# PEER expert rows: how TensorE and VectorE share the v rows, and how many gathered rows are held

## The chip, the cores and the metric

The kernel runs on one core of a Trainium2 chip. The number is device time in microseconds (us) of one execution. TensorE (PE; its weight loads are PEld) multiplies, VectorE (DVE) and ScalarE (ACT) do elementwise work, GpSimd (POOL) issues the gathers, SyncE (SP) issues the plain loads, and 16 DMA engines move the data.

## The reference, cut to what matters

One decoder layer on 512 tokens of width 1024, all float32: a mixer (latent attention beside retention), cross-attention over 256 memory tokens, and a product-key expert mixer (PEER). The part that matters here is the last one:

```python
def peer_ffn(a, w_pq, sub_keys, u_experts, v_experts):
    ...
    q = (t @ w_pq).reshape(T, PEER_HEADS, 2, PEER_DKEY // 2)
    s = jnp.einsum('thpd,pkd->thpk', q, sub_keys)
    top_s, top_i = lax.top_k(s, PEER_TOPK)            # then the 16 best pairs of 16 x 16
    ...
    expert, gate = i1 * PEER_KEYS + i2, softmax(best_s)
    def one_block(tb, eb, gb):                        # a block is 128 tokens
        u = u_experts[eb]
        act = gelu(einsum('thkd,td->thk', u, tb))
        return einsum('thk,thkd->td', gb * act, v_experts[eb])
```

For each of 512 tokens and 8 expert heads, 16 rows of 1024 floats are fetched from `u_experts` and dotted with the token, and 16 rows of `v_experts` are added up with weights gate times gelu. With blocks of 128 tokens that is 4 blocks x 8 heads = 32 heads (numbered 0 to 31 below, head n belongs to block n // 8), each with 16 u gathers and 16 v gathers of 128 x 1024 floats: 1024 gathers in all.

## The kernel before, in words

**Dense part.** The four blocks go in two groups, blocks 0 and 1, then 2 and 3. A group runs through norm, projections, attention, retention, output product, cross-attention and, last, the expert choice: for each of 8 query products (`pq`, line 569, PE) there is a score product (`ps`, line 789, PE) for each of the two blocks, from which DVE takes the top 16 keys (`choose_keys`, lines 1296 to 1304) and the best 16 pairs (`choose_pairs`, 1309 to 1337). The last DVE step of it writes `expert`, which POOL waits for before it gathers for that head. A softmax over the chosen scores (`soft`, 937) is done by ACT.

**Expert part.** POOL goes through the 32 heads in order: it copies the indices to a stage tile (1557) and issues 16 u gathers and 16 v gathers (1564), each into the next slot of a ring, `rows`, of `ROWS` = 12 slots. Before each it waits until the slot's earlier row has been used, by DVE (semaphore `dve_used`) or PE (`pe_used`). A head is 33 steps:

- steps 0 to 15: DVE multiplies the u row with the token and sums it to one dot (1227; the token sits in PSUM)
- step 16: ACT takes the gelu (912), DVE multiplies with the gate (`pick_w`, 1238)
- steps 17 to 32: v row k. For even k DVE adds weight times row to its sum (1244; the sum is `h_sb`, and from head 24 on a PSUM tile). For odd k ACT builds a diagonal matrix from the weights (`diag`, 919) and PE multiplies it with the row into two PSUM banks, `banks[6]` and `banks[7]` (491). One row on PE is two matmuls of 512 columns in the program and four records in the profile.

After the 8 heads of a block, `take_sum` (1266 to 1269, DVE) waits for all of PE's rows of the block and adds both sums; then `expert_tokens` (1281) puts the next block's tokens into PSUM.

**What sets the order.** Each engine runs its program in a fixed order. `step_plan` spreads the 528 steps of heads 0 to 15 over the places from the choice stage of group 0 to that of group 1, and the 264 steps of heads 16 to 23 over the choice stage of group 1 and what is left of it ("late"). At each place DVE, ACT and PE call `hook`, which runs the steps planned there; PE runs them 5 steps later (`PE_LAG`), except at the end of a block, where it catches up. So between two dense products of PE stand v rows, and PE does the dense product only when those rows are done. In the choice stage three places lie between the score product of a group's first block and that of its second, and one between that and the next query product. Heads 24 to 31 follow with nothing beside them. `diag` has 8 tiles, one for each odd k; ACT waits before tile k until PE has used it in the head before.

POOL (all heads), and the other engines for heads 24 and later, run these steps in hardware loops of `UNROLL` = 3 heads a turn (`in_loops`, 205), with counts kept in registers (`Head.times`). Three heads are 96 rows, a multiple of 12 slots.

The diff touches the functions below.

Of the kernel before, what the change touches and what calls it, by code (L numbers as in the profile page):

```python
# [21 lines left out]
P = 128  # L22
ALU = mybir.AluOpType
# [6 lines left out]
NBLK = SEQ // P  # L30
# [21 lines left out]
DVE_ROWS = TOPK + len(DVE_PICKS)  # L52
PE_ROWS = len(PE_PICKS)
# [132 lines left out]
assert UNROLL * 2 * TOPK % ROWS == 0  # L186
# [3 lines left out]
class Head:  # L190

    def __init__(self, at, turn=0):
        self.at, self.turn = at, turn

    def times(self, per_head, more):

        return self.turn * (UNROLL * per_head) + (self.at * per_head + more)

    def slot(self, row):
        return (self.at * 2 * TOPK + row) % ROWS

    def landed(self, row):

        return self.turn * (16 * UNROLL * 2 * TOPK // ROWS) + 16 * ((self.at * 2 * TOPK + row) // ROWS + 1)


def in_loops(eng, first, last, body):

    turns = (last - first) // UNROLL
    if turns > 1:
        with eng.Fori(0, turns) as turn:
            for u in range(UNROLL):
                body(Head(first + u, turn))
        first += turns * UNROLL
    for n in range(first, last):
        body(Head(n))
# [61 lines left out]
def build_trunk(nc, t, out, consts):  # L280
# [9 lines left out]
    with ExitStack() as ctx:  # L290
# [30 lines left out]
        diag = sb("diag", [P, PE_ROWS, P])  # L321
# [141 lines left out]
        def _(pe):  # L463
# [17 lines left out]
            def expert_step(head, step, start=False, stop=False):  # L481

                k = step - TOPK - 1
                if k not in PE_PICKS:
                    return
                nth_pick = PE_PICKS.index(k)
                s = head.slot(TOPK + k)
                pe.wait_ge(diag_ready, head.times(PE_ROWS, nth_pick + 1))
                pe.wait_ge(row_in[s], head.landed(TOPK + k))
                for i in range(2):  # L490
                    ins = pe.matmul(banks[SUM_BANK + i][:, :], diag[:, nth_pick, :],  # L491
                                    rows[:, s, i * 512:(i + 1) * 512], start=start, stop=stop)
                ins.then_inc(pe_used, 1)
# [4 lines left out]
            def experts(steps):  # L498
                for at_step in steps:
                    n, step = divmod(at_step, HEAD_STEPS)  # L500
                    start = n % PH == 0 and step == TOPK + 1 + PE_PICKS[0]
                    if start and n:
                        pe.wait_ge(sum_taken.sem, n // PH)
                    expert_step(Head(n), step, start, n % PH == PH - 1 and step == 2 * TOPK)
# [294 lines left out]
            for b in GROUPS[-1]:  # L799
                if loop_from >= (b + 1) * PH:  # L800
                    continue
                first, last = max(loop_from, b * PH), (b + 1) * PH - 1
                if first % PH == 0:

                    experts(range(first * HEAD_STEPS, (first + 1) * HEAD_STEPS))
                    first += 1

                def head_steps(head):
                    for step in range(HEAD_STEPS):
                        expert_step(head, step)  # L810

                in_loops(pe, first, last, head_steps)
                experts(range(last * HEAD_STEPS, (last + 1) * HEAD_STEPS))
# [51 lines left out]
        def _(act):  # L865
# [41 lines left out]
            def expert_step(head, step):  # L907

                k = step - TOPK - 1
                if step == TOPK:  # L910
                    act.wait_ge(dve_used, head.times(DVE_ROWS, DVE_ROWS + TOPK))
                    nc.scalar.activation(acts[:, :], dots[:, :], ACT.Gelu).then_inc(gelu_ready, 1)  # L912
                    act.wait_ge(gelu_ready, head.times(1, 1))
                    act.wait_ge(weights_ready, head.times(1, 1))
                elif k in PE_PICKS:
                    nth_pick = PE_PICKS.index(k)
# [23 lines left out]
            def hook(g):  # L940

                for at_step in plan[(g, place[0])]:
                    n, step = divmod(at_step, HEAD_STEPS)
                    expert_step(Head(n), step)
# [195 lines left out]
            def head_steps(head):  # L1140
                for step in range(HEAD_STEPS):
                    expert_step(head, step)
# [5 lines left out]
            in_loops(act, loop_from, FINAL_FROM, head_steps)  # L1148
            for b in range(NBLK - 1):
                final_root(b)  # L1150
            in_loops(act, FINAL_FROM, NBLK * PH, head_steps)
# [4 lines left out]
        def _(dve):  # L1156
# [64 lines left out]
            def expert_step(head, b, step):  # L1221

                sums = h_psum if b * PH >= loop_from else h_sb[:, b, :]
                if step < TOPK:
                    s = head.slot(step)
                    dve.wait_ge(row_in[s], head.landed(step))
# [3 lines left out]
                elif step == TOPK:  # L1230
                    dve.wait_ge(gelu_ready, head.times(1, 1))
                    if not (isinstance(head.turn, int) and head.at == 0):
                        dve.wait_ge(diag_ready, head.times(PE_ROWS, 0))
                    if isinstance(head.turn, int):
                        g_n = gate[:, head.at, :]
                    else:
                        g_n = gate[:, bass.ds(head.times(1, 0), 1), :].rearrange("p a k -> p (a k)")
                    nc.vector.tensor_tensor(pick_w[:, :], acts[:, :], g_n, ALU.mult).then_inc(weights_ready, 1)  # L1238
                    dve.wait_ge(weights_ready, head.times(1, 1))
                elif step - TOPK - 1 in DVE_PICKS:  # L1240
                    k = step - TOPK - 1
                    s = head.slot(TOPK + k)
                    dve.wait_ge(row_in[s], head.landed(TOPK + k))
                    nc.vector.scalar_tensor_tensor(sums, rows[:, s, :], pick_w[:, k:k + 1], sums,  # L1244
                                                   ALU.mult, ALU.add).then_inc(dve_used, 1)
                    dve.wait_ge(dve_used, head.times(DVE_ROWS, DVE_ROWS + TOPK + DVE_PICKS.index(k) + 1))
# [3 lines left out]
            def hook(g):  # L1250

                for at_step in plan[(g, place[0])]:
# [3 lines left out]
                    expert_step(Head(n), n // PH, step)  # L1256
# [5 lines left out]
            def take_sum(b):  # L1262

                dve.wait_ge(pe_used, PE_ROWS + (b + 1) * PH * PE_ROWS)
# [75 lines left out]
            dve.sem_inc(dve_used, DVE_ROWS)  # L1340
            dve.sem_inc(pe_used, PE_ROWS)
# [174 lines left out]
            for b in GROUPS[-1]:  # L1516
                if b * PH >= loop_from:
                    expert_tokens(b)

                def head_steps(head):  # L1520
                    for step in range(HEAD_STEPS):
                        expert_step(head, b, step)

                if b < NBLK - 1:
                    in_loops(dve, max(loop_from, b * PH), (b + 1) * PH, head_steps)
                else:
                    in_loops(dve, b * PH, FINAL_FROM, head_steps)

                    dve.wait_ge(g_rows_in, 32)
                    for done in range(b):  # L1530
                        final_norm(done)
                    in_loops(dve, FINAL_FROM, NBLK * PH, head_steps)
# [5 lines left out]
        def _(pool):  # L1538
            def slot_free(head, row):

                at, old = divmod(head.at * 2 * TOPK + row - ROWS, 2 * TOPK)
                before = Head(at, head.turn)
                if old < TOPK:
# [67 lines left out]
```

## Time and profile before

| what | us |
|---|---|
| median of 3 runs (lowest, highest) | 1986.22 (1984.43, 1986.83) |
| profiled execution: its own time | 1983.79 |
| profiled execution: span of the profile | 1981.5 |
| PE busy, share of the span | 1244.2, 63% |
| DVE busy | 1416.4, 71% |
| ACT busy | 372.6, 19% |
| POOL busy | 1027.2, 52% |
| DMA, moved | 621.92 MB, mean 314 GB/s |

The first gather is issued at 379.6 us, the last at 1962.5 us, and the program ends 19 us later, after the last additions and the last norm. Shares over the whole span hide that the stages differ: the section with rows has the busy time by stage. A DVE or PE row of the timeline that begins with a start time gives the start, the duration, the engine, the line and the shapes; in brackets stands how long the engine idled before it and what ended that.

### The profile page before, as it was taken

Reading aid. Unit: us, or ns where it says so; the run is one execution under the profiler, and the core shown is the slowest. Engines: PE = TensorE matmul, PEld = TensorE weight load, DVE = VectorE, ACT = ScalarE, POOL = GpSimd, SP = SyncE. Lnnn points to the kernel's source line nnn. Section 1 sums busy time; section 2 is a strip of 40 time slices with the busy share of each in tenths; the row PEclk is TensorE's granted clock in tenths of the full one; section 3 lists DMA queues with packets and bytes.
Section 4 is the critical chain, followed back from the end, with each engine's and each line's share of the span. In section 5 each row is a group of like instructions: output and inputs, shape, how many; then the busy total and the mean of one; then the engine's idle time right before and its main releaser. Section 6 shows DMA issues by size and latency. Waiting matters only on the chain. (4 is left out here: it accounts for less than half of the span.)

```text
span 1981.5 us, 17791 instructions
## 1 busy us (share of the span) xinstructions
PE 1244.2 (63%) x4342; PEld 813.2 (41%) x4342; DVE 1416.4 (71%) x3046; ACT 372.6 (19%) x916; POOL 1027.2 (52%) x1092
## 2 busy tenths in 40 slices
PE   7799889745538567887668786465545333335443
PEld 6588678623315233555445554243322111111111
DVE  1213412599898898778776767899989998776676
ACT  4421121211112332222112202011011110010101
POOL 0000000265465556745566665667667666777774
PEclk9899899967768878889788898687777666767776
DMA  6232222599888889999999999899999999999997
GB/s 215 89 137 90 107 107 107 193 354 350 295 323 302 307 291 413 368 351 344 355 385 372 407 358 418 332 363 358 353 333 371 352 338 383 406 404 403 394 416 313
DMA packets 165981, 621.92 MB, mean 314 GB/s; under 512 B 23184, under 2 KB 23440, under 8 KB 156944
## 3 DMA queue, kind: packets, MB, share of 16 engines
q0 software_dynamic: 147456, 536.94, 70.8%
q1 hardware_dynamic: 18448, 84.06, 11.1%
q8 instruction: 35, 0.57, 0.1%
q14 instruction: 42, 0.34, 0.0%
HBM read 618.83 MB, written 2.10 MB: 313 GB/s over the span
## 5 line engine op out<-in xcount | busy, mean ns | idle before, releaser
L491 PE MATMUL psum<-rows,diag 128*128 128x512 f32 x1024 | 543.2, 683 | 546.4 <-ACT diag L919 410.8
L1564 POOL DMA_INDIRECT rows<-in_v_experts,stage_v x512 | 505.1, 986 | 300.2 <-issue 113.8
L1227 DVE CUSTOM_DVE_ANT_0 rows<-rows,psum 128x1024 f32<-128x1024 f32 x512 | 601.9, 1218 | 45.8 <-DMA rows<-in_u_experts,stage_u 39.3
L1564 POOL DMA_INDIRECT rows<-in_u_experts,stage_u x512 | 503.6, 984 | 249.4 <-issue 119.9
L491 PEld LDWEIGHTS psum<-rows,diag 128*128 128x128 f32 x1024 | 215.5, 220 | 840.2 <-ACT diag L919 365.7
L1244 DVE SCALAR_TENSOR_TENSOR h_sb<-rows,pick_w,h_sb 128x1024 f32<-128x1024 f32 x192 | 247.0, 1286 | 35.3 <-DMA rows<-in_v_experts,stage_v 28.4
L1557 POOL COPY stage_u<-expert 128x16 uint32 (+1 forms) x32 | 11.7, 365 | 386.4 <-DVE expert L1337 386.2
L569 PE MATMUL psum<-a_t,w_ring 128*128 128x256 f32 x768 | 172.1, 384 | 4.8 <-DVE a_t L1192 4.8
L569 PEld LDWEIGHTS psum<-a_t,w_ring 128*128 128x128 f32 x768 | 147.6, 193 | 29.0 <-issue 9.7
L555 PE MATMUL psum<-w_ring,a_t 128*128 128x256 f32 (+1 forms) x704 | 150.5, 375 | 3.5 <-DVE a_t L1192 3.2
L555 PEld LDWEIGHTS psum<-w_ring,a_t 128*128 128x128 f32 x704 | 131.6, 192 | 23.6 <-issue 7.5
L1244 DVE SCALAR_TENSOR_TENSOR psum<-rows,pick_w,psum 128x1024 f32<-128x1024 f32 x64 | 82.5, 1289 | 62.0 <-DMA rows<-in_v_experts,stage_v 61.3
L874 ACT ACTIVATE scratch<-psum 128x256 f32<-128x256 f32 (+4 forms) x108 | 46.9, 434 | 365.3 <-PE psum L569 191.4
L691 PE MATMUL psum<-w_ring,a_t 128*128 128x256 f32 x512 | 114.1, 383 | 0.0
L691 PEld LDWEIGHTS psum<-w_ring,a_t 128*128 128x128 f32 x512 | 97.7, 193 | 14.5 <-issue 1.9
L919 ACT ACTIVATE diag<-cst,pick_w 128x128 f32<-128x128 f32 x256 | 82.5, 390 | 17.5 <-DVE pick_w L1238 5.5
L912 ACT ACTIVATE acts<-dots 128x16 f32<-128x16 f32 x32 | 6.9, 216 | 344.0 <-DVE dots L1227 343.7
L912 ACT ACT_TABLE_LOAD x26 | 33.4, 1283 | 192.6 <-DVE dots L1227 192.3
L937 ACT ACTIVATE soft<-best,small 128x16 f32<-128x16 f32 x32 | 9.8, 308 | 288.5 <-DVE best L1316 288.4
L520 PE MATMUL psum<-cst,mix 128*128 128x128 f32 x160 | 31.1, 371 | 50.4 <-DVE mix L1175 29.8
L1216 DVE TENSOR_TENSOR h_sb<-h_sb,psum 128x256 f32<-128x256 f32 x32 | 13.5, 421 | 61.7 <-PE psum L555 61.0
L520 PEld LDWEIGHTS psum<-cst,mix 128*128 128x128 f32 x160 | 27.1, 196 | 56.2 <-DVE mix L1175 22.9
(149 smaller groups left out, 1232.6 us busy)
## 6 DMA issues: line engine op xcount, KB each, us to landing
w_ring<-in_w SPq DMA_DIRECT2D x70, 1024.0 KB, 6.8
rows<-in_u_experts,stage_u POOLq DMA_INDIRECT x512, 6.2
rows<-in_v_experts,stage_v POOLq DMA_INDIRECT x512, 6.2
w_ring<-in_w SPq DMA_DIRECT2D x4, 576.0 KB, 4.5
h_sb<-in_x SPq DMA_DIRECT2D x4, 512.0 KB, 5.9
out<-h_sb SPq DMA_DIRECT2D x4, 512.0 KB, 6.3
w_ring<-in_w SPq DMA_DIRECT2D x2, 640.0 KB, 9.0
rows<-in_mem SPq DMA_DIRECT2D x2, 512.0 KB, 14.2
```

The lines of the kernel that those rows point to most:

```text
L491: ins = pe.matmul(banks[SUM_BANK + i][:, :], diag[:, nth_pick, :], rows[:, s, i * 512:(i + 1) * 512], start=start, stop=stop)
L520: ins = pe.transpose(tl.ap[0:rows_out, i * P:(i + 1) * P], src(i), ident)
L555: ins = pe.matmul(tl.ap[:, 0:width], a_t[:, c, j * P:(j + 1) * P], w[:, c, 0:width], start=c == 0, stop=c == DC - 1)
L569: ins = pe.matmul(tl.ap[:, 0:len(blocks) * P], w[:, c, i * P:(i + 1) * P], a_t[:, c, 0:len(blocks) * P], start=c == 0, stop=c == DC - 1)
L691: ins = pe.matmul(tl.ap[:, half * CW:(half + 1) * CW], a_t[:, c, j * P:(j + 1) * P], w[:, c, :], start=c == 0, stop=c == DC - 1)
L874: nc.scalar.activation(dst, src, ACT.Copy).then_inc(tl.free[0], 1)
L912: nc.scalar.activation(acts[:, :], dots[:, :], ACT.Gelu).then_inc(gelu_ready, 1)
L919: nc.scalar.activation(diag[:, nth_pick, :], ident, ACT.Copy, scale=pick_w[:, k:k + 1])\
L1216: last_read(nc.vector.tensor_tensor(hb, hb, tl.ap[:, 0:CW], ALU.add), tl)
L1227: nc.vector.tensor_tensor_reduce(out=rows[:, s, :], in0=rows[:, s, :], in1=t_psum, scale=1.0, scalar=0.0, op0=ALU.mult, op1=ALU.add, accum ...
L1244: nc.vector.scalar_tensor_tensor(sums, rows[:, s, :], pick_w[:, k:k + 1], sums, ALU.mult, ALU.add).then_inc(dve_used, 1)
L1564: nc.gpsimd.indirect_dma_start(rows[:, s, :], None, table[0], bass.IndirectOffsetOnAxis(ap=stage[:, k:k + 1], axis=0)).then_inc(row_in[s], 16)
```

## The change

Four edits. (1) `PE_SHARE` gives, by head, how many of the 16 v rows PE adds: 12 in heads 0 to 6 and 15 to 23, 8 elsewhere. With 12, DVE has rows k = 0, 4, 8, 12 and PE the others; with 8 it is as before. (2) The ring has 13 slots in place of 12. (3) `diag` stays at 8 tiles (`DIAGS`), used in turn over all PE rows: ACT's 9th diagonal of a head waits for PE's first row of that head. (4) Since 96 is no multiple of 13, the hardware loops go; all heads are written out on all engines, with constants in place of register arithmetic.

```diff
-ROWS = 12
-UNROLL = 3
+ROWS = 13
...
-DVE_PICKS = [k for k in range(TOPK) if k % 2 == 0]
-PE_PICKS = [k for k in range(TOPK) if k not in DVE_PICKS]
+PE_SHARE = (12,12,12,12,12,12,12,8,8,8,8,8,8,8,8,12,12,12,12,12,12,12,12,12,8,8,8,8,8,8,8,8)
+DVE_PICKS = [[i * TOPK // (TOPK - n) for i in range(TOPK - n)] for n in PE_SHARE]
+PE_PICKS = [[k for k in range(TOPK) if k not in picks] for picks in DVE_PICKS]
+DIAGS = 8
...
+def slot_of(head, row):
+    return (head * 2 * TOPK + row) % ROWS
+def landed(head, row):
+    return 16 * ((head * 2 * TOPK + row) // ROWS + 1)
+def dve_done(head, row):
+    own = row + 1 if row < TOPK else TOPK + DVE_PICKS[head].index(row - TOPK) + 1
+    return sum(TOPK + len(picks) for picks in DVE_PICKS[:head]) + own
+def pe_before(head):
+    return sum(len(picks) for picks in PE_PICKS[:head])
+def pe_done(head, k):
+    return pe_before(head) + PE_PICKS[head].index(k) + 1
...
             # PE, expert_step
-                if k not in PE_PICKS:
+                if k not in PE_PICKS[head]:
...
-                nth_pick = PE_PICKS.index(k)
-                s = head.slot(TOPK + k)
-                pe.wait_ge(diag_ready, head.times(PE_ROWS, nth_pick + 1))
-                pe.wait_ge(row_in[s], head.landed(TOPK + k))
+                s = slot_of(head, TOPK + k)
+                turn_no = pe_done(head, k)
+                pe.wait_ge(diag_ready, turn_no)
+                pe.wait_ge(row_in[s], landed(head, TOPK + k))
...
             # ACT, expert_step
-                    act.wait_ge(pe_used, head.times(PE_ROWS, nth_pick + 1))
-                    nc.scalar.activation(diag[:, nth_pick, :], ident, ACT.Copy, scale=pick_w[:, k:k + 1])\
-                        .then_inc(diag_ready, 1)
+                    turn_no = pe_done(head, k)
+                    if turn_no > DIAGS:
+                        act.wait_ge(pe_used, turn_no - DIAGS)
+                    nc.scalar.activation(diag[:, (turn_no - 1) % DIAGS, :], ident, ACT.Copy,
+                                         scale=pick_w[:, k:k + 1]).then_inc(diag_ready, 1)
...
             # DVE, expert_step
-                elif step - TOPK - 1 in DVE_PICKS:
+                elif step - TOPK - 1 in DVE_PICKS[head]:
...
             # POOL
-                at, old = divmod(head.at * 2 * TOPK + row - ROWS, 2 * TOPK)
...
+                old_head, old = divmod(head * 2 * TOPK + row - ROWS, 2 * TOPK)
+                if old_head < 0:
+                    return
+                if old < TOPK or old - TOPK in DVE_PICKS[old_head]:
+                    pool.wait_ge(dve_used, dve_done(old_head, old))
+                else:
+                    pool.wait_ge(pe_used, pe_done(old_head, old - TOPK))
...
-            in_loops(pool, 0, NBLK * PH, chosen_gathers)
+            for head in range(NBLK * PH):
+                pool.wait_ge(expert_ready.sem, head + 1)
+                gathers(head)
```

The order on PE in the choice stage of group 1, from the query product ahead of head 17's v rows to a score product behind head 18's. First before the change; L491 is v rows (two matmuls a row), L569 a query product, L789 a score product:

```order
352 L491 MATMUL psum<-rows,diag 128x512 x16
353 L789 MATMUL psum<-sk,scratch 128x128 x2
354 L569 MATMUL psum<-a_t,w_ring 128x256 x16
355 L789 MATMUL psum<-sk,scratch 128x128 x2
356 L491 MATMUL psum<-rows,diag 128x512 x8
357 L789 MATMUL psum<-sk,scratch 128x128 x2
358 L491 MATMUL psum<-rows,diag 128x512 x6
359 L569 MATMUL psum<-a_t,w_ring 128x256 x16
360 L789 MATMUL psum<-sk,scratch 128x128 x2
361 L491 MATMUL psum<-rows,diag 128x512 x2
```

The same place on PE after the change, where the lines are L481, L559 and L779:

```order
352 L481 MATMUL psum<-rows,diag 128x512 x24
353 L779 MATMUL psum<-sk,scratch 128x128 x2
354 L559 MATMUL psum<-a_t,w_ring 128x256 x16
355 L779 MATMUL psum<-sk,scratch 128x128 x2
356 L481 MATMUL psum<-rows,diag 128x512 x12
357 L779 MATMUL psum<-sk,scratch 128x128 x2
358 L481 MATMUL psum<-rows,diag 128x512 x10
359 L559 MATMUL psum<-a_t,w_ring 128x256 x16
360 L779 MATMUL psum<-sk,scratch 128x128 x2
361 L481 MATMUL psum<-rows,diag 128x512 x2
```

Ahead of the score product in row 353 now stand 12 rows in place of 8; ahead of those in rows 357 and 360 stand 6 and 11 rows of head 18 in place of 4 and 7.

DVE at the end of head 18's v steps, before (L1244 is a v row on DVE, L1296 to L1304 take keys from a score product, L1227 is a u row of head 19, here two lines each):

```order
1627 L1337 SCALAR_TENSOR_TENSOR expert<-picked 128x16
1628 L1244 SCALAR_TENSOR_TENSOR h_sb<-rows,pick_w,h_sb 128x1024 x3
1629 L1296 MAX key_s<-psum 128x8 x2
1630 L1298 MATCH_REPLACE scratch<-key_s,psum 128x128 x2
1631 L1300 MAX key_s<-scratch 128x8 x2
1632 L1302 MAX_INDEX key_i<-key_s,scratch 128x8 x2
1633 L1303 MAX_INDEX key_i<-key_s,psum 128x8
1634 L1304 MAX_INDEX key_i<-key_s,psum 128x8
1635 L1244 SCALAR_TENSOR_TENSOR h_sb<-rows,pick_w,h_sb 128x1024
1636 L1227 ISA rows,dots<-rows,psum 128x1024
```

The same place on DVE after the change:

```order
1623 L1311 SCALAR_TENSOR_TENSOR expert<-picked 128x16
1624 L1218 SCALAR_TENSOR_TENSOR h_sb<-rows,pick_w,h_sb 128x1024 x2
1625 L1270 MAX key_s<-psum 128x8 x2
1626 L1272 MATCH_REPLACE scratch<-key_s,psum 128x128 x2
1627 L1274 MAX key_s<-scratch 128x8 x2
1628 L1276 MAX_INDEX key_i<-key_s,scratch 128x8 x2
1629 L1277 MAX_INDEX key_i<-key_s,psum 128x8
1630 L1278 MAX_INDEX key_i<-key_s,psum 128x8
1631 L1204 ISA rows,dots<-rows,psum 128x1024
```

Two of the four v rows that stood here are gone from DVE; the score products that it waits for stand where they stood.

## Rows read from the trace of the kernel before

**Rows 1.** Windows: stretch, length, busy by engine, clock, DMA share, GB/s.
```profile
416.00:799.60 383.60, 232.83 (x730) 136.61 (x730) 344.26 (x848) 86.78 (x211) 222.59 (x234) 0.78 0.88 326
799.60:1222.00 422.40, 329.88 (x1217) 227.94 (x1218) 304.39 (x530) 86.51 (x199) 265.24 (x277) 0.89 0.95 371
1222.00:1662.00 440.00, 205.43 (x565) 111.40 (x563) 404.15 (x953) 59.93 (x145) 291.25 (x305) 0.73 0.94 353
1662.00:1981.50 319.50, 138.27 (x256) 52.26 (x256) 228.96 (x306) 31.87 (x87) 221.16 (x245) 0.72 0.98 390
```

**Rows 2.** Groups: line, shapes, count | busy, mean ns | idle before.
```profile
L1227 DVE CUSTOM_DVE_ANT_0 rows<-rows,psum 128x1024 f32<-128x1024 f32 x512 | 601.9, 1218 | 45.8 <-DMA rows<-in_u_experts,stage_u 39.3 <-DVE h_sb L1216 0.6 <-DVE mix L1484 0.4
L491 PE MATMUL psum<-rows,diag 128*128 128x512 f32 x1024 | 543.2, 683 | 546.4 <-ACT diag L919 410.8 <-DMA rows<-in_v_experts,stage_v 135.5
L1244 DVE SCALAR_TENSOR_TENSOR h_sb<-rows,pick_w,h_sb 128x1024 f32<-128x1024 f32 x192 | 247.0, 1286 | 35.3 <-DMA rows<-in_v_experts,stage_v 28.4
```

**Rows 3.** Timeline of POOL: within a turn, at a new turn, after the loop.
```profile
1733.79 0.96 POOL L1564 DMA_INDIRECT rows<-in_v_experts,stage_v  x1 [0.88 <-POOL stage_v L1557]
...
1754.50 0.96 POOL L1564 DMA_INDIRECT rows<-in_u_experts,stage_u  x1 [0.91 <-DVE psum L1244]
1755.76 0.94 POOL L1564 DMA_INDIRECT rows<-in_u_experts,stage_u  x1 [0.30 <-issue]
...
1907.61 0.94 POOL L1564 DMA_INDIRECT rows<-in_v_experts,stage_v  x1 [0.30 <-issue]
```

**Rows 4.** Waits from 416 to 1662: who waited for whom, total, times, longest.
```profile
PE psum L491 <- ACT diag L919: 334.6, 33, 32.5
...
POOL rows L1564 <- PE psum L491: 106.5, 65, 11.6
...
DVE h_sb L1244 <- DMA rows<-in_v_experts,stage_v: 28.4, 21, 3.1
...
DVE rows L1227 <- DMA rows<-in_u_experts,stage_u: 22.2, 21, 4.2
...
DVE key_s L1296 <- PE psum L789: 18.4, 6, 5.2
```

**Rows 5.** Timeline of PE, then DVE, in head 18's v steps.
```profile
1386.26 5.32 PE L491 MATMUL psum<-rows,diag 128*128 128x512 f32 x12
1391.41 7.07 PE L569 MATMUL psum<-a_t,w_ring 128*128 128x256 f32 x32
1398.32 0.61 PE L789 MATMUL psum<-sk,scratch 128*128 128x128 f32 x4
...
1399.78 0.49 DVE L1296 MAX8 key_s<-psum 128x8 f32<-128x128 f32 x2
```

**Rows 6.** Timeline of PE, then DVE, in head 0's v steps.
```profile
416.54 9.77 PE L491 MATMUL psum<-rows,diag 128*128 128x512 f32 x16 [22.33 <-ACT diag L919]
431.82 5.52 PE L491 MATMUL psum<-rows,diag 128*128 128x512 f32 x8 [5.51 <-ACT diag L919]
...
441.06 7.07 PE L569 MATMUL psum<-a_t,w_ring 128*128 128x256 f32 x32
447.96 1.05 PE L789 MATMUL psum<-sk,scratch 128*128 128x128 f32 x8
...
448.61 0.50 DVE L1296 MAX8 key_s<-psum 128x8 f32<-128x128 f32 x2 [0.97 <-PE psum L789]
```

**Rows 7.** Timeline of PE in head 21's v steps.
```profile
1516.15 6.07 PE L491 MATMUL psum<-rows,diag 128*128 128x512 f32 x8 [20.09 <-ACT diag L919]
1523.00 10.77 PE L491 MATMUL psum<-rows,diag 128*128 128x512 f32 x24 [0.77 <-ACT diag L919]
```

**Rows 8.** Timeline of PE, then DVE, at the end of block 2.
```profile
1622.84 10.57 PE L491 MATMUL psum<-rows,diag 128*128 128x512 f32 x24 [1.20 <-ACT diag L919]
...
1638.74 1.41 DVE L1269 TENSOR_TENSOR h_sb<-h_sb,psum 128x512 f32<-128x512 f32 x2
```

**Rows 9.** Timeline of DVE at head 15's end, where it waits for a score product.
```profile
1247.86 0.50 DVE L1296 MAX8 key_s<-psum 128x8 f32<-128x128 f32 x2 [3.78 <-PE psum L789]
```

More of the change, by code:

```diff
@@ L185 @@
 LATE = (0, 1, 2, 3, 5, 7, 9, 11)
-assert UNROLL * 2 * TOPK % ROWS == 0
 assert all(len(g) == 2 for g in GROUPS)
[L190 to L218, printed above, removed]
+def slot_of(head, row):
[9 more added lines that the diff above has]
+    return pe_before(head) + PE_PICKS[head].index(k) + 1
 def places_of(g):
@@ L320, in build_trunk @@
         stage_v = sb("stage_v", [P, TOPK], U32)
[L321 removed]
+        diag = sb("diag", [P, DIAGS, P])
         dots = sb("dots", [P, TOPK])
@@ L798, in _ @@
             experts(later)
[L799 to L813, printed above, removed]
+            experts(range(loop_from * HEAD_STEPS, NBLK * PH * HEAD_STEPS))
         @block.sync
@@ L943, in hook @@
                     n, step = divmod(at_step, HEAD_STEPS)
-                    expert_step(Head(n), step)
+                    expert_step(n, step)
                 if (g, place[0]) in late:
@@ L1138, in _, with heads @@
                 hook(len(GROUPS) - 1)
-            def head_steps(head):
-                for step in range(HEAD_STEPS):
-                    expert_step(head, step)
+            def heads(first, last):
+                for n in range(first, last):
+                    for step in range(HEAD_STEPS):
+                        expert_step(n, step)
             def final_root(b):
@@ L1230, in expert_step @@
                 elif step == TOPK:
[L1231 to L1239, printed above, removed]
[L1240 removed]
+                    dve.wait_ge(gelu_ready, head + 1)
+                    if head:
+                        dve.wait_ge(diag_ready, pe_before(head))
+                    nc.vector.tensor_tensor(pick_w[:, :], acts[:, :], gate[:, head, :], ALU.mult)\
+                        .then_inc(weights_ready, 1)
+                    dve.wait_ge(weights_ready, head + 1)
+                elif step - TOPK - 1 in DVE_PICKS[head]:
                     k = step - TOPK - 1
[L1242 to L1243 removed]
+                    s = slot_of(head, TOPK + k)
+                    dve.wait_ge(row_in[s], landed(head, TOPK + k))
                     nc.vector.scalar_tensor_tensor(sums, rows[:, s, :], pick_w[:, k:k + 1], sums,
                                                    ALU.mult, ALU.add).then_inc(dve_used, 1)
[L1246 removed]
+                    dve.wait_ge(dve_used, dve_done(head, TOPK + k))
             place = [0]
@@ L1255, in hook @@
                         expert_tokens(n // PH)
-                    expert_step(Head(n), n // PH, step)
+                    expert_step(n, n // PH, step)
                 if (g, place[0]) in late:
@@ L1514, in _, with heads @@
                 hook(len(GROUPS) - 1)
[L1516 to L1520, printed above, removed]
+            def heads(first, last):
+                for n in range(first, last):
                     for step in range(HEAD_STEPS):
[L1522 to L1532, printed above, removed]
+                        expert_step(n, n // PH, step)
+            expert_tokens(NBLK - 1)
+            heads(loop_from, FINAL_FROM)
+            dve.wait_ge(g_rows_in, 32)
+            for done in range(NBLK - 1):
+                final_norm(done)
+            heads(FINAL_FROM, NBLK * PH)
             take_sum(NBLK - 1)
```

46 lines of the change are left out of this document (15 added, 31 removed).

## The prediction, made before the changed kernel was run

> **What bounds the kernel now.** I read the windows by stage first. Between 416.0 and 799.6 us the v rows of heads 0 to 6 and the u rows of heads 1 to 7 are used, 54.8 us a head, with DVE busy 344 of 384 us; from 1222 to 1662 us nine heads (v rows of 15 to 23) take 48.9 us each, with DVE busy 404 of 440 [rows 1]. These are the heads whose split changes. Between them (heads 7 to 14) DVE is busy 304 of 422 us and PE 330: there the dense chain through PE counts. In the tail no engine is full, but the DMA share is 0.98 [rows 1] and POOL issues a gather every 0.94 + 0.30 = 1.24 us [rows 3]. A head of 32 gathers with two stage copies (0.21 us and a gap 0.6 us longer) takes 32 x 1.24 + 2 x 0.8 = 41.3 us. That is the floor of a head: below it no shift of work helps, and the eight tail heads sit on it.
>
> The waits come next. In the stretch with dense work PE waits 335 us for a diagonal, so it looks free; but DVE waits 18.4 us in six places for a score product, POOL 106.5 us for slots whose row waits for PE, and DVE 28.4 + 22.2 = 50.6 us for rows to land [rows 4]. Free time on PE lies mostly before `pick_w`, when DVE is at its u rows and PE has nothing it may add. The question is what PE does after `pick_w`.
>
> **The change: the work that moves.** 16 heads x 4 rows = 64 rows leave DVE: 64 x 1.286 = 82.3 us [rows 2], 5.1 us a head. PE gets them at 5.32 / 3 = 1.77 us a row when it runs without a gap [rows 5], but 9.77 us for the first four after a long wait [rows 6], 6.07 us for the first two in another head [rows 7]. The mean is 543.2 / 256 = 2.12 us [rows 2], so PE gets 64 x 2.12 = 136 us. A PE row costs more than the DVE row it replaces. I take 1.88 for an added row, a little above, since not each follows at once, and 9.8 + 8 x 1.88 = 24.8 us for 12 rows after `pick_w`; DVE needs 4 x 1.3 = 5 us for its four and some 9 us of expert choice beside them.
>
> **Where the gain arrives in full.** Where no dense product of PE that DVE needs stands behind the added rows, DVE keeps its 5.2 us (5.1 and a wait on its own semaphore for each row). Head 21: PE adds its eight rows in 6.07 + 0.77 + 10.77 us [rows 7] with nothing else; four more end at about 25 us. The slot of the last v row is then free, three more gathers (3.7 us), about 6 us to land and 2 us to the next `pick_w` make 37, under the 44.9 us that DVE will need. So -5.2. Head 22 likewise. In head 4 PE is ahead of DVE with the attention scores by more than the added rows: -5.0. In head 17 the 12 rows end 2 us after DVE comes for the product behind them: -3.2. Together -18.6 us.
>
> **Where it is eaten.** The order shows the places: DVE stands at a score product, PE must first do all rows that are planned 5 steps or more back. In head 18, 7 rows become 11 ahead of the second product. In the trace that part of PE is without a gap: rows, product 7.07 us, score product done at 1398.32 + 0.61 = 1398.9, and DVE uses it at 1399.8 [rows 5]. With 4 x 1.88 = 7.5 us more it is done at 1406.4, though DVE could be there at 1399.8 - 5.2 = 1394.6: +6.6 us against before, where -5.2 was there to be had. Head 16: two added rows ahead of a product that DVE waits for already, less one v row behind it: +2.3. Head 6: the same with an attention score: +2.6. Together +11.5.
>
> **Where both about cancel.** Head 0: before, PE does 4 rows in 9.77 us and idles 5.51 us for a diagonal, because ACT has to wait for DVE's choice [rows 6]. With six rows in the first part that idle time is filled, and DVE's choice comes 2.6 us earlier. 0.5 + 24.8 + score 0.6 + product 7.1 + score 0.6 = 33.6 us after `pick_w` (416.0), against 32.6 in the trace (448.61) [rows 6]: +1.0. By the same sum: head 1 -0.3, 2 +0.3, 3 -1.0, 5 +1.0, 19 +0.6, 20 +0.2. Head 15, where DVE waits 3.78 us already [rows 9]: +1.8. Head 23: PE's last row ends 1633.4, DVE comes for the sum at 1638.7 [rows 8]; with four more rows and the 1.20 us gap filled PE ends 1639.5, so +0.8. Together +4.4. Sum of the split: -18.6 + 11.5 + 4.4 = -2.7 us, of 82 removed. Bounds, since slacks of 1 to 5 us decide in a dozen places: -60 and +25, the rivals (a) and (b).
>
> **The 13th slot.** DVE's 50.6 us of waits for rows [rows 4] lie in 12 stretches of up to 11.9 us, ten of them in heads 7 to 14, and they begin where POOL stood at a slot that PE had not freed. One more slot shortens a stretch by up to one row, 1.2 us: at most 14 us. Where the dense chain waits for PE rather than DVE nothing is gained. I take half, -7 us; bounds 0 and -14 (a loss is excluded: each gather waits for an earlier row than before, and no other wait is added). In the tail no gather waits for a slot, so 0.
>
> **Diagonals, ACT.** 64 more; the tail's 64 take under 32 us, all that ACT does there, and ACT is busy 60 and 87 us of 440 and 384 where they come [rows 1]; ACT's 9th to 12th wait for PE's first to fourth row, done by 10 us after `pick_w`, before the plan asks for them. 0; bounds 0 and +1.5 us a head where the attention's exponentials stand behind them (three heads, +5).
>
> **Unrolled code.** The gather is 1.24 us in a loop and the same behind it, and the first gather of a new turn has a gap of 0.91 us, where the one behind the other stage copy has 0.88 [rows 3]. The register work is hidden behind the issue. 0. Bounds: -1 (ten turns), and up to +8 us if POOL's longer program makes it pause now and then in the tail, where nothing hides it. The Trainium skill (Runtime: NRT & Kernel Launch, Instruction fetch mechanics) says that a taken branch outside the fetched pages stalls on fetching its target, and that kernels therefore prefer full unrolling; by that rule the loops cost something that now goes. The row at a turn shows no such stall on POOL.
>
> **The sum.** -2.7 - 7 = -9.7 us against the profiled execution's 1983.8 us (span 1981.5 and 2.3 around it) gives 1974.1. The median shown is 2.4 us above that execution; so 1976.5 us.
>
> **Rivals.** (a) DVE's time is kept. DVE is 90 and 92% busy in both windows [rows 1]; if the places where DVE meets PE move along with it, 82 us go, less what the gather floor takes (48.9 - 5.1 = 43.8 a head is still above 41.3) and the first seven heads' own waits: about -60, 1926 us. For: PE's 335 us of waits. Against: those waits lie before `pick_w`, and the part of PE in head 18 has no gap to fill [rows 5]. The Trainium skill (Perfetto Trace Analysis, Optimizing Scalar/DVE Operations) speaks for it, in that work of a saturated DVE may be given to another engine. (b) Slower: PE is late everywhere. The idle time that I fill (3 to 5.5 us in seven of the heads that cancel) may stay, because the diagonals still come late or because PE's rows behind a wait run at 3.0 us each, as the first two of head 21 do [rows 7]. Then these heads cost about 3.5 us more each, +25 in all: 1986.2 - 9.7 + 25 = 2002 us. It decides from the point where 12 rows take 28 us or more after `pick_w`. (c) Nothing tells: the split sums to -2 and the ring only moves waits, 1984 us. (d) The loops cost more than the turn's row shows, on all four engines: with as much as 1 us for each of POOL's ten turns the forecast falls by 10, to 1966.5 us.
>
> **Chances.** Forecast (own range 1964 to 1990) 0.52; (a) 0.13; (b) 0.22; (c) 0.10; (d) 0.03. A measurement here tells 0.2%, 4 us, from no change: faster means under 1982.2. The forecast gives 0.35 faster, 0.11 same, 0.06 slower; (a) 0.13 faster; (b) 0.02 same, 0.20 slower; (c) 0.01, 0.07, 0.02; (d) 0.02, 0.01, 0. Together 0.51, 0.21, 0.28. The range leaves out (a) and a little above (b): 1950 to 2004.
>
> **What would show it.** Per step: L1244 on `h_sb` 128 times in place of 192, PE's row matmuls still 1024 + 256 records; in head 18 a wait of DVE (keys from a score product) of about 12 us that was none; DVE's waits for score products up from 18 us to some 50; heads 21 and 22 about 45 us apart; DVE's waits for landing rows down from 50.6 to 40 or less; tail heads still 41.3 us and 1.24 us a gather. The prediction is wrong if DVE's waits for PE stay near 18 us (then (a)), if PE's 12 rows take over 28 us (then (b)), or if a gap of POOL that nothing ends shows up again and again.

## The result, and the profile after

| | us |
|---|---|
| before, median of 4 runs (lowest, highest) | 1985.33 (1982.96, 1986.83) |
| after, median of 4 runs | 1958.08 (1957.52, 1958.67) |
| ratio, 95% interval | 0.9871 [0.9851, 0.9891] |
| after, span of the profiled execution | 1956.8 |

The change makes the kernel 27 us faster, 1.3%. The forecast was 1976.5 us, 10 us less than before: the direction was right, and the time lies inside the outer bounds of 1950 to 2004, but it is below the forecast's own range of 1964 to 1990, and the gain was nearly three times as large. So the question is where 17 us more came from.

The windows of the profile after, by the same stages as [rows 1] (stretch, length, busy by engine with its instructions, clock, DMA share, GB/s):

```profile
414.40:786.20 371.80, 266.23 (x842) 151.44 (x842) 308.74 (x820) 94.93 (x239) 220.71 (x235) 0.84 0.91 338
786.20:1202.20 416.00, 331.80 (x1217) 228.53 (x1218) 303.52 (x531) 86.58 (x199) 265.17 (x277) 0.89 0.96 376
1202.20:1640.90 438.70, 261.28 (x709) 137.27 (x707) 359.43 (x918) 71.55 (x181) 280.75 (x306) 0.80 0.94 356
1640.90:1956.80 315.90, 138.49 (x256) 52.56 (x256) 228.89 (x306) 30.59 (x86) 218.57 (x243) 0.73 0.98 393
```

Against [rows 1], heads 0 to 6 became 11.8 us shorter, 7 to 14 6.4, 15 to 23 only 1.3, the tail 3.6, and the start before 416 us 1.6. DVE lost 35.5 and 44.7 us of work in the two stretches with the new split; TensorE's granted clock rose there from 0.78 to 0.84 and from 0.73 to 0.80. The groups that answer to [rows 2], for the whole span:

```profile
L481 PE MATMUL psum<-rows,diag 128*128 128x512 f32 x1280 | 638.6, 654 | 455.2 <-ACT diag L895 364.8 <-DMA rows<-in_v_experts,stage_v 90.3
L1204 DVE CUSTOM_DVE_ANT_0 rows<-rows,psum 128x1024 f32<-128x1024 f32 x512 | 601.3, 1218 | 43.1 <-DMA rows<-in_u_experts,stage_u 37.4 <-DVE h_sb L1193 0.6 <-DVE mix L1456 0.4
L1218 DVE SCALAR_TENSOR_TENSOR h_sb<-rows,pick_w,h_sb 128x1024 f32<-128x1024 f32 x128 | 164.8, 1287 | 30.9 <-DMA rows<-in_v_experts,stage_v 26.4
```

The 64 rows moved as planned (x192 became x128, and 256 more PE records). Against the kernel before they cost PE 638.6 - 543.2 = 95.4 us, 1.49 us each, not the 1.88 that the prediction took. The waits that answer to [rows 4], from 414.4 to 1640.9 us (who waited for whom, total, times, longest):

```profile
PE psum L481 <- ACT diag L895: 251.3, 20, 25.1
...
POOL rows L1526 <- PE psum L481: 137.0, 91, 10.0
...
DVE key_s L1270 <- PE psum L779: 60.2, 12, 11.3
...
DVE h_sb L1218 <- DMA rows<-in_v_experts,stage_v: 26.4, 21, 2.5
DVE rows L1204 <- DMA rows<-in_u_experts,stage_u: 21.0, 15, 3.4
```

DVE's waits for score products went from 18.4 to 60.2 us (the prediction said some 50). Its waits for landing rows were to fall from 50.6 to 40 or less; they stand at 26.4 + 21.0 = 47.4. One hit and one miss, and the experiments show that the miss hides a large effect.

### The profile page after: what moved, and what is told of

Its sections match the earlier page's. It is cut to its first block and busy times, and to the rows that moved or that the text cites. A ratio compares the mean times of both kernels' runs of the same rounds, so it can differ in the third digit from the quotient of the medians.

```text
span 1956.8 us, 17009 instructions
## 1 busy us (share of the span) xinstructions
PE 1334.1 (68%) x4598; PEld 852.9 (44%) x4598; DVE 1335.0 (68%) x2982; ACT 391.3 (20%) x979; POOL 1013.3 (52%) x1092
## 5 line engine op out<-in xcount | busy, mean ns | idle before, releaser
L481 PE MATMUL psum<-rows,diag 128*128 128x512 f32 x1280 | 638.6, 654 | 455.2 <-ACT diag L895 364.8
L1526 POOL DMA_INDIRECT rows<-in_u_experts,stage_u x512 | 495.5, 968 | 269.9 <-issue 115.5
L481 PEld LDWEIGHTS psum<-rows,diag 128*128 128x128 f32 x1280 | 260.9, 211 | 799.8 <-ACT diag L895 412.2
L1519 POOL COPY stage_u<-expert 128x16 uint32<-128x16 uint32 x32 | 9.6, 299 | 383.0 <-DVE expert L1311 382.9
L1218 DVE SCALAR_TENSOR_TENSOR h_sb<-rows,pick_w,h_sb 128x1024 f32<-128x1024 f32 x128 | 164.8, 1287 | 30.9 <-DMA rows<-in_v_experts,stage_v 26.4
L559 PE MATMUL psum<-a_t,w_ring 128*128 128x256 f32 x768 | 172.3, 383 | 4.5 <-DVE a_t L1169 4.5
L559 PEld LDWEIGHTS psum<-a_t,w_ring 128*128 128x128 f32 x768 | 147.3, 193 | 29.3 <-issue 9.5
L895 ACT ACTIVATE diag<-cst,pick_w 128x128 f32<-128x128 f32 x320 | 102.3, 390 | 26.7 <-PE psum L481 10.8
L1270 DVE MAX8 key_s<-psum 128x8 f32<-128x128 f32 x64 | 15.9, 289 | 71.8 <-PE psum L779 71.4
```

The costliest lines, as they stand in the source:

```text
L481: ins = pe.matmul(banks[SUM_BANK + i][:, :], diag[:, (turn_no - 1) % DIAGS, :], rows[:, s, i * 512:(i + 1) * 512], start=start, stop=stop)
L559: ins = pe.matmul(tl.ap[:, 0:len(blocks) * P], w[:, c, i * P:(i + 1) * P], a_t[:, c, 0:len(blocks) * P], start=c == 0, stop=c == DC - 1)
L895: nc.scalar.activation(diag[:, (turn_no - 1) % DIAGS, :], ident, ACT.Copy, scale=pick_w[:, k:k + 1]).then_inc(diag_ready, 1)
L1270: link(nc.vector.max(values[:, p, 0:8], scores[p]), hold=p == 1)
L1526: nc.gpsimd.indirect_dma_start(rows[:, s, :], None, table[0], bass.IndirectOffsetOnAxis(ap=stage[:, k:k + 1], axis=0)).then_inc(row_in[s], 16)
```

## The experiments

A ratio is the kernel's time over that of the kernel before, measured in the same session; the time of the kernel before was 1982.8 to 1985.3 us in the sessions. The table has the lengths of stages, from the end of one `pick_w` to another, in the profile of each kernel:

| stretch | before | no loops | slot only | split only | both (after) |
|---|---|---|---|---|---|
| start | 416.0 | 415.6 | 413.1 | 414.0 | 414.4 |
| heads 0 to 6 | 383.6 | 385.7 | 379.9 | 378.1 | 371.8 |
| heads 7 to 14 | 422.4 | 423.1 | 419.1 | 424.3 | 416.0 |
| heads 15 to 23 | 440.0 | 441.6 | 441.5 | 441.4 | 438.7 |
| tail and end | 319.5 | 319.5 | 317.0 | 319.1 | 316.0 |

Heads 7 to 14, with one and the same work, scatter from 413.7 to 419.1 us over seven profiles with 13 slots; a difference of 2 or 3 us in that stretch says nothing by itself. Each column is one execution, and its sum can be off the kernel's median: the profiled execution without loops took 1987.35 us for a median of 1982.66.

**No loops, nothing else** (`unroll_only`):

```diff
-ROWS = 13
+ROWS = 12
-PE_SHARE = (12,...,12,8,...,8,12,...,12,8,...,8)
+PE_SHARE = (8,...,8)
```

> The changed kernel with 12 slots and 8 rows for TensorE in every head: of the change only the code without loops is left. The whole change took 27.2 us off (1985.3 to 1958.1). Theory S (the split was mis-sized, loops cost nothing): no difference, 1985 us within 3. Theory L (the loops cost about 0.5 to 1 us a turn on some engines; this is what the start and the tail gained, 5 us, and a part of what heads 0 to 6 gained): 1972 to 1979 us, with tail heads at 41.3 us and none of the 2 us pauses of POOL that the kernel before has in two places. Theory R (the 13th slot gives most of it): 1985 us.

Measured: 1982.66 us beside 1982.77 of before, ratio 0.9998 [0.9983, 1.0013]. The loops cost nothing that shows within 3 us, and theory L falls; POOL's two pauses of 2 us, which it expected to go, stayed. The Trainium skill (Runtime: NRT & Kernel Launch, Instruction fetch mechanics) has a taken branch stall when its target is outside the fetched pages; with some ten turns on POOL and more on three engines, no run here shows such a cost.

**Only the slot** (`ring_only`: as the one above, with `ROWS = 13`).

> 13 slots, 8 rows for TensorE in every head, no loops. Theory S: as the kernel without loops and 12 slots, less 7 us that come in heads 7 to 14 only: 1978 us, and heads 0 to 6 as before within 1.5 us. Theory L: 1965 to 1972. Theory R (the slot also helps heads 0 to 6, where the next u rows are asked for earlier): 1965 to 1970 us, with heads 0 to 6 already 8 to 12 us shorter.

Measured: 1968.42 us, ratio 0.9923 [0.9903, 0.9942]: 14.2 us below the kernel without loops, where 7 were forecast. That is theory R's time, but heads 0 to 6 became only 5.8 us shorter (385.7 to 379.9), not 8 to 12.

**Only the split** (`split_only`: the changed kernel with `ROWS = 12`).

> The new split with 12 slots, no loops. Theory S: the 27 us less the slot's 7: 1965 us, heads 0 to 6 about 12 us shorter than before. Theory L: 1985 less the loops' 6 to 13 us, less some 5 of the split: 1967 to 1974. Theory R: 1980 us or above, for without the slot POOL stands at slots that PE now frees 10 us later and DVE then waits for rows. Together with the kernel with only the slot it tells whether the two parts add (sum of their changes against the kernel without loops within 3 us of the whole) or need each other.

Measured: 1980.19 us, ratio 0.9983 [0.9969, 0.9997], 2.5 us below the kernel without loops, as theory R said. The two parts need each other: by their ratios the slot is 15.3 us, the split 3.4, the whole change 25.6. The 6.9 us left over are between 1 and 13 with the three intervals combined. DVE's waits show where it lies. Split only, then slot only, each between the first and the 25th `pick_w`:

```profile
DVE key_s L1270 <- PE psum L779: 56.1, 11, 10.3
DVE rows L1204 <- DMA rows<-in_u_experts,stage_u: 35.9, 29, 6.0
DVE h_sb L1218 <- DMA rows<-in_v_experts,stage_v: 32.0, 25, 3.3
```

```profile
DVE h_sb L1218 <- DMA rows<-in_v_experts,stage_v: 24.2, 21, 2.2
DVE key_s L1270 <- PE psum L779: 18.9, 6, 5.1
...
DVE rows L1204 <- DMA rows<-in_u_experts,stage_u: 9.5, 11, 1.8
```

The split alone raises the waits for rows from 47.3 us (27.0 + 20.3 without loops) to 67.9, because four more slots a head come free only when PE is through; the slot alone lowers them to 33.7; both together end at 47.4. So the slot takes 13.6 us of waits off the old split and 20.5 off the new one. The prediction sized it on waits that were there before the split made more.

**12 rows in heads 0 to 6 only**, 13 slots (`split_front`).

> 13 slots, 12 rows for TensorE in heads 0 to 6 and 8 in all others. Theory S: the gain of heads 0 to 6 is the split's (12 us), heads 15 to 23 sum to -1: 1959 us, as the whole change within 3 us. Theory R or L: heads 0 to 6 gain the same with 8 rows as with 12, so this kernel stands with the one that has only the slot, within 3 us.

Measured: 1963.12 us, ratio 0.9895 [0.9873, 0.9918]. Heads 0 to 6 take 371.8 us, as in the changed kernel, and 379.9 with the slot alone: in the profiles this gain is the split's, 8.1 us, where the prediction's terms for these heads sum to -1.4. The times show less of it: 5.3 us below the kernel with the slot alone, and 5.0 above the changed kernel, so neither theory's 3 us is met.

**12 rows in heads 15 to 23 only** (`split_back`).

> 13 slots, 12 rows for TensorE in heads 15 to 23 only. By the prediction's terms (18 +6.6, 16 +2.3, 15 +1.8, the others negative, -1.3 in sum) and by the profiles (heads 15 to 23 take 441.5 us with 8 rows, 438.7 with 12): 1965 to 1968 us, 0 to 3 less than with the slot alone (1968.4). If a TensorE row at 1.36 us in place of 1.88 told here as well as in heads 0 to 6: 1960 us or below.

Measured: 1967.20 us, ratio 0.9915 [0.9901, 0.9929], 1.2 us below the kernel with the slot alone, and 438.5 us for those heads against 441.5: -3.0, near the forecast of -1.3. The cheaper PE row did not show as a further gain there.

**The cost of an added row, taken half away** (`half_cost`):

```diff
-                for i in range(2):
+                for i in range(1 if k % 2 == 0 else 2):
                     ins = pe.matmul(banks[SUM_BANK + i][:, :], diag[...
```

> The changed kernel, but of the four rows that TensorE has more in heads 0 to 6 and 15 to 23 it adds only the second half of the columns: 64 half rows are left out, so the output lacks them. An added row costs TensorE 1.36 us by the groups (638.6 us with 320 rows, 551.7 with 256), a half 0.68, four in a head 2.7 us. Theory M (what the split gives back is TensorE's time ahead of the score products): 2.7 us less in each of the heads 0, 1, 2, 15, 16, 18, 19, where VectorE waits over 2.7 us for such a product, and up to 2 us in some others: 16 to 24 us less, 1936 to 1942, and VectorE's waits for score products down by as much. Theory K (VectorE waits there for the late diagonals, that is for ScalarE and its own choice, so TensorE's own time is not what counts): less than 5 us off, 1953 us or above.

Measured: 1932.86 us, ratio 0.9730 [0.9696, 0.9764]; the profiled span is 1932.7 us, 24 below the changed kernel's. DVE's waits for score products over the whole span, after and here:

```profile
DVE key_s L1270 <- PE psum L779: 71.4, 13, 11.3
```

```profile
DVE key_s L1270 <- PE psum L779: 56.1, 9, 11.2
```

Head by head the period (from one `pick_w` to the next) fell by 2.0, 2.9, 2.1, 2.3, 4.0 and 1.6 us in 0, 1, 15, 16, 18 and 19 (2.7 expected), not in head 2 (+0.6); elsewhere it went from 3.6 us less (head 23) to 3.0 more (head 21). Theory K falls and theory M holds: PE's own time ahead of what DVE takes from it is what the split gives back. Two things are not as M said. The time is 3 us below its range. And of the fall in DVE's waits for all products of PE up to head 24, 119.5 to 91.1 us, only 15 us are at score products; the rest is mostly at attention scores and outputs and at the sums of blocks. Slots that come free earlier are not the cause: DVE's waits for landing rows stood at 47.4 us and then at 49.9.

**A longer lag** (`lag8`: `PE_LAG = 8` in place of 5).

> The changed kernel with PE_LAG 8 in place of 5: at each place in the order where TensorE gives VectorE something, up to three rows fewer must be added ahead of it. Theory M: two of three in the list are TensorE's, at 1.36 us, so 2 to 4 us less in heads 16 and 18, up to 3 in heads 0, 1, 2, 15 and 19, where a product stands inside the rows, nothing in 17, 20 to 22; less the rows that become free later and then make VectorE wait for landing rows: 5 to 15 us less, 1943 to 1953. Theory K: no gain, or 3 to 10 us slower because slots come free later: 1958 to 1968.

Measured: 1989.50 us, ratio 1.0020 [1.0003, 1.0036]: 31 us slower than the changed kernel, against both theories' numbers. Heads 0 to 2 took 149.3 us in place of 162.6 and heads 15 to 23 432.3 in place of 438.7, as theory M said; but heads 3 and 5 took 32 us more, and heads 7 to 14, which no theory named, 16.6 us more (432.6 for 416.0). The waits in heads 0 to 6 with the longer lag:

```profile
POOL rows L1526 <- PE psum L481: 102.7, 37, 17.7
...
DVE rows L1204 <- DMA rows<-in_u_experts,stage_u: 41.4, 14, 12.3
```

In the changed kernel these were 59.5 (longest 10.0) and 9.0 us. In heads 7 to 14 DVE's waits for u rows went from 6.2 to 38.8 us. Rows put off free their slots late, and the next head's u rows land late. That this tells where dense products stand between PE's rows fits both places, but was not tested by itself.

**12 rows only where they gained** (`tuned`: `PE_SHARE` 12 in heads 0 to 5, 17, 20 to 22, else 8).

> 13 slots; 12 rows for TensorE in heads 0 to 5, 17 and 20 to 22 only, 8 in all others. By the periods of the heads in the profiles, head 6 then is 2.4 us shorter than in the changed kernel, 16 2.4, 18 6.2, 19 0.9, 23 0.2 and 15 0.2 longer: 12 us less, 1946 us, if a head's gain does not depend on its neighbours' split (theory M). If the 12 rows of the neighbours are needed (VectorE that comes earlier only waits in the next head), no more than 5 us less: 1953 us or above.

Measured: 1944.22 us, ratio 0.9786 [0.9754, 0.9817], forecast 1946. Head 18 is back at 47.6 us, 16 at 50.5, 6 at 40.2, and the heads that gained keep most of it (22 all, 21 three of four us). Theory M again.

**With 6 rows in heads 7 to 14** (`tuned_dense`).

> As the kernel before it in this list, and TensorE has 6 rows in place of 8 in heads 7 to 14, where VectorE is busy 324 of 416 us and waits 43 us for TensorE's products. Theory M: two rows less are 2.7 us of TensorE and 2.6 us more of VectorE a head; where VectorE waits for TensorE's products (5 us a head in the mean) about 2 us a head come back, 10 us less than the kernel before it in this list. Against it: rows freed by VectorE later, and its waits for landing rows: then 5 us slower to no difference.

Measured: 1943.03 us, the same ratio: no difference that the times show, though these heads took 408.1 us in its profile against 418.6. Theory M's further 10 us did not come; in the same two profiles heads 0 to 6, with the same work, took 374.0 us against 369.8.

**11 slots** (`slots11`: 8 rows everywhere, no loops).

> 8 rows for TensorE in every head, no loops, 11 slots. What a slot is worth: 12 to 13 slots took 14 us off (1982.7 to 1968.4), and VectorE's waits for landing rows fell from 47 to 33 us between the first and the last head before the tail. Theory E (each slot is worth one gather, 1.24 us, in every stretch in which VectorE comes for a row that landed late, with more stretches the fewer slots there are): 11 slots cost 14 to 25 us more than 12, 1997 to 2008 us, and waits for rows above 60 us. Theory N (the 13th was a lucky one: it moved POOL's 2 us pause out of the tail and let the tail begin one gather further, 3 us, and the rest is in two heads): 11 slots cost under 10 us, 1983 to 1992 us. Either way the tail begins one gather later: its first head 1 us longer.

Measured: 1998.06 us, ratio 1.0065 [1.0051, 1.0079]: inside theory E's times and outside N's. By the ratios it is 13 us more than with 12 slots, one below E's 14 to 25 and above N's 10; the waits for rows are 37.0 + 26.4 = 63.4 us, above 60 as E said. Nearly all of it is in heads 7 to 14 (434.2 us against 423.1; heads 9, 10 and 12 +4.5, +4.7, +3.3). DVE's waits for u rows, from the first to the 25th `pick_w`, with 11 slots:

```profile
DVE rows L1204 <- DMA rows<-in_u_experts,stage_u: 37.0, 34, 5.3
```

They were 20.3 us with 12. The tail's first head is 1 us longer, as expected, and the tail as a whole as long as with 12.

**The lag by head** (`lag_by_head`, from the 12-row choice of `tuned`):

```diff
+LONG_LAG = (0, 1, 2, 18, 19, 20)
-                now = len(later) if ends else max(0, len(later) - PE_LAG)
+                lag = 8 if later and later[-1] // HEAD_STEPS in LONG_LAG else PE_LAG
+                now = len(later) if ends else max(0, len(later) - lag)
```

> 13 slots, 12 rows for TensorE in heads 0 to 5, 17 and 20 to 22 (1944.2 us by itself), and a lag of 8 steps in heads 0 to 2 and 18 to 20, of 5 elsewhere. With 8 everywhere heads 0 to 2 took 149.3 us in place of 162.6 and heads 3 and 5 32 us more. If heads 3 and 5 lose by their own late rows (theory H): 13 us less in heads 0 to 2 and 2 to 4 in 18 to 20, 1927 to 1930 us. If the late rows of heads 0 to 2 are what heads 3 and 5 pay for (theory Q): 1950 us or above.

Measured: 1928.05 us, ratio 0.9717 [0.9700, 0.9734]: theory H. Heads 0 to 2 take 149.2 us, head 3 67.2 and head 5 52.3, so what heads 3 and 5 lost was by their own late rows.

**The same with 6 rows in heads 7 to 14** (`lag_by_head_d`).

> As the kernel before it in this list, with 6 rows in place of 8 for TensorE in heads 7 to 14. In the profiles that made these heads 10 us shorter (408.1 against 418.6), in the times 1 us. If the profile is right: 1918 to 1921 us; if the times are: 1926 to 1929 us.

Measured: 1926.04 us, ratio 0.9705 [0.9691, 0.9718]: 59 us below before and 32 below the changed kernel, the best of all. What the six rows add is within the intervals.

## Why the prediction was partly right

**Right.** Loops: 0, confirmed within 3 us. Heads 21 and 22: -4.3 and -5.1 us for -5.2 each. Head 21 in the profile after, to lay beside [rows 7], has its 12 rows in one piece, done long before DVE needs them:

```profile
1503.24 23.76 PE L481 MATMUL psum<-rows,diag 128*128 128x512 f32 x48 [16.58 <-ACT diag L895]
```

Head 18, the largest term: +6.3 for +6.6, head 16 +2.7 for +2.3. PE, then DVE in head 18 after, to lay beside [rows 5]:

```profile
1370.47 0.61 PE L779 MATMUL psum<-sk,scratch 128*128 128x128 f32 x4
1370.91 8.75 PE L481 MATMUL psum<-rows,diag 128*128 128x512 f32 x20
1379.50 7.07 PE L559 MATMUL psum<-a_t,w_ring 128*128 128x256 f32 x32
1386.40 0.61 PE L779 MATMUL psum<-sk,scratch 128*128 128x128 f32 x4
```

```profile
1371.18 0.50 DVE L1270 MAX8 key_s<-psum 128x8 f32<-128x128 f32 x2 [2.78 <-PE psum L779]
1387.05 0.50 DVE L1270 MAX8 key_s<-psum 128x8 f32<-128x128 f32 x2 [8.31 <-PE psum L779]
```

PE has no gap, and DVE waits 2.78 + 8.31 = 11.1 us where it waited for nothing (about 12 said). Head 4 gave -3.9 for -5.0, head 17 -2.0 for -3.2.

**The step that failed first: the slot's term** ("I take half, -7 us; bounds 0 and -14"). It measured -14.2 us by itself and 23 under the new split (1980.19 less 0.9871 x 1982.8). So the sum of the two terms left out what they do together, 6.9 us by the ratios, and the slot's own part was half of what it measured. Three parts of the term were wrong. First, the waits it was to shorten were read before the split, which adds 20 us to them. Second, the waits in heads 0 to 6 were put aside ("ten of them in heads 7 to 14"); these heads took 379.9 and 381.1 us in the two profiles with 13 slots and the old split there, 383.6 to 385.7 in the three with 11 or 12. In heads 7 to 14 the slot gave what was forecast: 423.3 us in the mean of three profiles with 12 slots, 416.2 in seven with 13 and the same rows and lag there. Third, "in the tail no gather waits for a slot, so 0" is true inside the tail, but not at its beginning, and it leaves out POOL's pauses. From head 24's `pick_w` to head 31's it took 288.2 to 288.9 us in four profiles with 11 or 12 slots and 284.7 to 286.5 in ten with 13. Head 24 is 1.3 us shorter, one gather of 1.24 us [rows 3], since POOL enters the tail one slot further ahead (with 11 slots this head is 1.0 us longer than with 12). And POOL pauses. Before, then after:

```profile
1837.27 0.96 POOL L1564 DMA_INDIRECT rows<-in_u_experts,stage_u  x1 [0.88 <-DVE psum L1244]
1840.39 0.94 POOL L1564 DMA_INDIRECT rows<-in_u_experts,stage_u  x1 [2.15 <-issue]
```

```profile
898.94 0.94 POOL L1526 DMA_INDIRECT rows<-in_v_experts,stage_v  x1 [0.31 <-DVE dots L1204]
902.05 1.80 POOL L1526 DMA_INDIRECT rows<-in_v_experts,stage_v  x1 [2.18 <-issue]
```

With 12 slots, in all three profiles, the 930th gather comes after a gap of 2.1 us in place of 0.30: in head 29, in the tail, where nothing hides it. In none of the ten with 13 slots is there a gap over 1.3 us that nothing ends in the tail; they have it at the 316th, 417th or 619th gather, in heads 9, 13 and 19 (one also at the 114th, in head 3). With 11 it is the 423rd, 2.05 us, in head 13, and the 835th, 1.44 us, in the tail. So in these fourteen profiles the number of slots, and not the loops or the split, goes with whether a pause falls in the tail; which of the earlier gathers have one differs between kernels with the same slots, and there the gap can be longer (3.3 us at the 417th, 8.8 at the 619th in `lag8`). What makes it was not found.

**The second: TensorE's price of an added row** ("I take 1.88 for an added row"). Between the kernel with only the slot and the changed one PE's row matmuls went from 551.7 to 638.6 us, 1.36 us for each of the 64. With only the slot:

```profile
L481 PE MATMUL psum<-rows,diag 128*128 128x512 f32 x1024 | 551.7, 692 | 540.5 <-ACT diag L895 470.8 <-DMA rows<-in_v_experts,stage_v 69.6
```

Head by head between these two, an added row cost 1.03 to 1.17 us in heads 0, 1, 2 and 5, and 1.77 to 1.85 in heads 16, 18, 19 and 21. The reason is in the timeline of head 1. Before:

```profile
472.80 10.66 PE L491 MATMUL psum<-rows,diag 128*128 128x512 f32 x20 [16.43 <-ACT diag L919]
488.08 3.78 PE L491 MATMUL psum<-rows,diag 128*128 128x512 f32 x4 [4.62 <-ACT diag L919]
491.66 1.06 PE L789 MATMUL psum<-sk,scratch 128*128 128x128 f32 x4
492.51 4.12 PE L491 MATMUL psum<-rows,diag 128*128 128x512 f32 x8
```

After:

```profile
470.44 17.90 PE L481 MATMUL psum<-rows,diag 128*128 128x512 f32 x36 [16.42 <-ACT diag L895]
488.18 0.61 PE L779 MATMUL psum<-sk,scratch 128*128 128x128 f32 x4
488.62 5.32 PE L481 MATMUL psum<-rows,diag 128*128 128x512 f32 x12
```

Before, one row (x4) behind an idle time of 4.62 us takes 3.78 us. In the changed kernel the idle time is filled with rows and the three rows of x12 take 5.32, 1.77 each. Windows give the granted clock, first of that one row before, then of the last 8 us of the nine rows (x36) after, where the idle time was:

```profile
488.10:491.80 3.70, 3.70 (x5) 1.64 (x6) 3.56 (x7) 0.51 (x2) 2.92 (x3) 0.50 0.95 335
```

```profile
480.00:488.10 8.10, 8.10 (x20) 3.61 (x19) 7.62 (x22) 1.98 (x7) 6.27 (x7) 1.00 0.85 303
```

0.50 is the lower level, 1.2 GHz, and 1.00 is 2.4 GHz. The Trainium skill (TensorE: Matmul & The Clock Gate, Part 1: The HAM clock gate) has the engine fall to half its clock after idling; the trace agrees, with 0.50 behind the idle time of 4.62 us. The prediction filled the idle time, but took 1.88 us for each of the eight rows behind the first four. Twelve rows took 18.35 + 5.32 = 23.7 us in head 0 and 17.90 + 5.32 = 23.2 in head 1, for its 24.8. Its sum also laid end to end groups that in the trace overlap by 0.2 us, some 0.7 us in all. So DVE begins on the product that it needs 31.9 and 31.4 us after `pick_w`, not 33.6. Heads 0, 1, 2 and 5 gave -0.8, -2.4, -2.4 and -2.0, in sum -7.6 us for +2.0. That is where the 8.1 us of the split in these heads come from; heads 3, 4 and 6 together changed by 0.8 us against the kernel with the slot alone. In head 0, to lay beside [rows 6]:

```profile
414.92 18.35 PE L481 MATMUL psum<-rows,diag 128*128 128x512 f32 x36 [22.01 <-ACT diag L895]
```

```profile
446.26 0.50 DVE L1270 MAX8 key_s<-psum 128x8 f32<-128x128 f32 x2 [4.95 <-PE psum L779]
```

In head 18 the rows ahead of the product ran without a gap at 1.77 us before too [rows 5]; there, as in head 16, an added row cost near the 1.88 that was taken, and the terms held.

**The split's sum of -2.7** agrees with the 2.5 us measured at 12 slots, but by luck. Two errors point opposite ways: in the profiles heads 0 to 6 gave 7.6 us at 12 slots (385.7 to 378.1) where the terms say 1.4, and 20 us of new waits for rows were not in the sum. That these two alone make the agreement is argued, not measured. **Rival (a)**, DVE's time kept, was wrong: its waits for score products took 42 of the 82 us, and its waits for PE's other products 23 more (54.4 us of waits for PE became 119.5). The place of the Trainium skill that the prediction names there (Perfetto Trace Analysis, Optimizing Scalar/DVE Operations) speaks of handing work to ScalarE or GpSimd; here it went to TensorE. **Rival (b)** was wrong too: the idle times were filled, and the 12 rows of a head took PE 20.8 to 24.1 us, below its point of 28.

**Open.** The start, before any v row is used, was 412.2 to 414.4 us in ten profiles with 13 slots and 414.0 to 416.0 in four with fewer; its 2 us were neither explained nor tested. POOL's pause has no cause yet. And what slot and split do only together, 6.9 us, has an interval from 1 to 13.

## What to carry to other kernels

Take work off a saturated engine only in the stretches where the engine that gets it has time ahead of the next hand-over: the same four rows gave 5 us in head 22 and cost 6 in head 18, and choosing split and lag by head took the gain from 26 to 59 us. A change of who frees a buffer and a change of how many buffers there are must be sized together, on the waits that the first will leave. Price added work from the stretch after the change: work that fills an idle time can also make what stands behind it cheaper (here a row cost 3.78 us behind an idle time and 1.77 in a running stretch).

## What the runs showed of the hardware that was not expected

One row on PE took 3.78 us at a granted clock of 0.50 behind 4.6 us without work, and 1.77 in a running stretch; where such idle times were filled (heads 0, 1, 2 and 5), an added row cost PE only 1.03 to 1.17 us. POOL's issue of gathers, 1.24 us apart, has a pause of about 2.1 us that no semaphore ends, at gathers that go with how many slots the ring has: the 930th in all three profiles with 12, the 316th in nine of ten with 13.
